# Weights shared by two token tiles, keys and values of two tiles together, output weights asked for later

## The edit

The blocks of x_m, z_m, k and v are listed in `wl` once for each pair of tiles, and the load of the next block follows the second tile's use: 12 blocks fewer are loaded. The recurrence's fills are written out one by one: x_m and the convolution of tile 1 come right after those of tile 0, z_m of tiles 0 and 1 stands in the first fill, keys and values of tiles 0 and 1 in the first and second, x_m of tiles 2 and 3 and z_m in the second and third, and all keys and values of tiles 2 and 3 in the last, ahead of km, vm, q and qc. The angles have two buffers. The second input tile is loaded at the start, and a tile's input buffer is given back after v instead of after z_m. The event `ldwo` moves from the end of the transposes of tile 3 to behind the projection of q of tile 1.

```diff
--- before.py
+++ after.py
@@ -115,11 +115,10 @@
 
     MM = 0.2147
     plan = []
-    wl = [("xm", 0, 0), ("xm", 1, 0), ("k", 0, 0), ("v", 0, 0)]
-    for j in range(4):
-        wl += [("zm", 0, j), ("zm", 1, j)]
-        if j < 3:
-            wl += [("xm", 0, j + 1), ("xm", 1, j + 1), ("k", 0, j + 1), ("v", 0, j + 1)]
+    twice = ("xm", "zm", "k", "v")
+    wl = []
+    for p in range(2):
+        wl += [("xm", 0, p), ("xm", 1, p), ("zm", 0, p), ("zm", 1, p), ("k", 0, p), ("v", 0, p)]
     wl += [("km", 0, 0), ("vm", 0, 0), ("q", 0, 0), ("qc", 0, 0)]
     for T in range(4):
         wl += [("za", 0, T), ("zc", 0, T)] + ([("q", 0, T + 1), ("qc", 0, T + 1)] if T < 3 else [])
@@ -130,8 +129,8 @@
 
         n = 2 * MM * (0.5 if kind == "km" else 1.0)
         ev = [(n, ("pj", kind, c, j, s)) for s in range(4)]
-        if c % 4 == min(4, last.get(kind, 4)) - 1:
-            g = wl.index((kind, c // 4, j))
+        if c % 4 == min(4, last.get(kind, 4)) - 1 and (kind not in twice or j % 2):
+            g = wl.index((kind, c // 4, j // 2 if kind in twice else j))
             if g + 3 < len(wl):
                 ev.append((0, ("ldw", g + 3)))
         return ev
@@ -142,40 +141,60 @@
     def unit(i, u):
         return [(4 * 0.06, ("U", i, u))]
 
-    def xm_conv(j):
-        ev = [(0, ("halo", j))] if j else []
-        for c in range(9):
-            if c < 8:
-                ev += tile("xm", c, j)
-            if c > 0:
-                ev.append((4 * MM, ("conv", c - 1, j)))
-        return ev
-
-    def kv(j, cs):
+    def xs(j, cs, convs=()):
+
         ev = []
         for c in cs:
-            ev += tile("k", c, j) + tile("v", c, j)
-        return ev + ([(0, ("kmr", j))] if cs[-1] == 3 else [])
-
-    def gates(j):
+            ev += tile("xm", c, j)
+            ev += [(4 * MM, ("conv", k, j)) for k in convs if k == c - 1]
+        return ev + [(4 * MM, ("conv", k, j)) for k in convs if k >= cs[-1]]
+
+    def gates(j, beside):
+
         ev = [(16 * 0.06, ("gate", j, ci)) for ci in range(4)] + [(0, ("gl", j))]
-        ev += tile("k", 0, j) + [(0.2, ("cum", j))]
+        ev += beside[0] + [(0.2, ("cum", j))]
         u = 0
-        for kind, c in (("v", 0), ("k", 1), ("v", 1)):
-            for e in tile(kind, c, j):
+        for more in beside[1:]:
+            for e in more:
                 ev.append(e)
                 if u < 6 and e[0]:
                     ev += unit(4 * j, u)
                     u += 1
         return ev
 
+    def half_tiles(kind, part, j):
+        return [e for c in range(4 * part, 4 * part + 4) for e in tile(kind, c, j)]
+
+    def kv(j, cs):
+        return [e for c in cs for e in tile("k", c, j) + tile("v", c, j)] + ([(0, ("kmr", j))] if 3 in cs else [])
+
+    def with_angles(ev, js):
+
+        steps = [s for j in js for s in [("trv", j, k) for k in range(4)] + [("tra", j)]]
+        n = len(ev) // len(steps)
+        out = []
+        for k, s in enumerate(steps):
+            out += ev[k * n:(k + 1) * n] + [(0, s)]
+        return out + ev[len(steps) * n:]
+
 
     first = [(0, ("G",))]
-    for e in xm_conv(0):
+    for e in xs(0, range(8), range(8)):
         first.append(e)
         if e[1][0] == "conv" and 3 <= e[1][1] < 7:
             first.append((0, ("trv", 0, e[1][1] - 3)))
-    plan += [e for _, e in first + [(0, ("ldx", 1)), (0, ("tra", 0))] + gates(0)]
+    first += [(0, ("tra", 0)), (0, ("halo", 1))]
+    plan += [e for _, e in first + gates(0, [tile("xm", 0, 1)] + [xs(1, (c,), (c - 1,)) for c in (1, 2, 3)])]
+
+
+    fills = [
+        xs(1, range(4, 8), range(3, 8)) + with_angles(tiles("zm", 0) + tiles("zm", 1), (1,)) + gates(1, [kv(0, (c,)) for c in (0, 1)]),
+        kv(0, (2, 3)) + [(0, ("ldx", 2))] + kv(1, range(4)) + [(0, ("ldx", 3)), (0, ("halo", 2))] + xs(2, range(8), range(8))
+        + [(0, ("halo", 3))] + gates(2, [tile("xm", c, 3) for c in range(4)]),
+        xs(3, range(4, 8)) + with_angles(tiles("zm", 2), (2, 3)) + [(4 * MM, ("conv", c, 3)) for c in range(8)] + half_tiles("zm", 0, 3)
+        + gates(3, [tile("zm", c, 3) for c in range(4, 8)]),
+        kv(2, range(4)) + [(0, ("ldx", 4)), (0, ("ldm",))] + kv(3, range(4)) + [(0, ("ldx", 5)), (0, ("trl", 0))]
+        + tiles("km", 0) + tiles("vm", 0) + tiles("q", 0) + tiles("qc", 0)]
 
 
     N = [(i, h) for i in range(16) for h in range(4)]
@@ -208,16 +227,7 @@
                     main.append((0.5, ("tr", j - 1, n - 3)))
                 if n == 7:
                     main.append((0, ("spill", j - 1)))
-        fill = kv(j, (2, 3)) + ([] if j < 3 else [(0, ("trl", 0)), (0, ("ldm",))])
-        for c in range(8):
-            fill += tile("zm", c, j)
-            if j < 3 and c % 2 == 1:
-                fill.append((0, ("trv", j + 1, c // 2)))
-        fill.append((0, ("ldx", j + 2)))
-        if j < 3:
-            fill += xm_conv(j + 1) + [(0, ("tra", j + 1))] + gates(j + 1)
-        else:
-            fill += tiles("km", 0) + tiles("vm", 0) + tiles("q", 0) + tiles("qc", 0)
+        fill = fills[j]
         plan += weave(main, fill)
     plan += [("num", 15, 3), ("bn", 15, 2), ("bn", 15, 3)]
 
@@ -252,7 +262,7 @@
         if T == 0:
             main += [(0, ("st1", 3)), (0, ("st2", 3)), (0, ("hn", 3, 0))]
             extra = [[(0.5, ("tr", 3, h))] + ([(0, ("hn", 3, h + 1))] if h < 3 else []) for h in range(4)]
-            extra[3] += [(0, ("spill", 3)), (0, ("ldln",)), (0, ("ldwo",)), (0, ("kmb",)), (0, ("ldcat", 0))]
+            extra[3] += [(0, ("spill", 3)), (0, ("ldln",)), (0, ("kmb",)), (0, ("ldcat", 0))]
         main += [(0.4, ("sc", idx)), (0.4, ("sc", idx + 1))]
         dens = []
         while idx < end:
@@ -272,7 +282,7 @@
         main += [(0.3, ("ot", g)) for _, g in dens]
         fill = []
         if T < 3:
-            fill += [(0, ("trl", T + 1))] + tiles("q", T + 1)
+            fill += [(0, ("trl", T + 1))] + tiles("q", T + 1) + [(0, ("ldwo",))] * (T == 0)
         else:
             fill.append((0, ("ldcat", 3)))
         sel = []
@@ -393,6 +403,7 @@
         POSI = view(78080, [P, 512], I32)
         TRIG = view(80128, [P, 1024], F32)
         COS, SIN = TRIG[:, 0:512], TRIG[:, 512:1024]
+        TRIGM = [TRIG, view(164272, [P, 1024], F32)]
 
         XM = [view(84224 + 8240 * s_, [P, 8, 515]) for s_ in range(2)]
         XC = [view(100704 + 8192 * s_, [P, 8, 512]) for s_ in range(2)]
@@ -478,7 +489,7 @@
         LN_S = float(np.log(SC256))
 
         def wslot(kind, c, j):
-            g = WL.index((kind, c // 4, j))
+            g = WL.index((kind, c // 4, j // 2 if kind in ("xm", "zm", "k", "v") else j))
             return g, g % 3
 
         def xslot(kind, j):
@@ -895,6 +906,7 @@
                     act.activation(out=XC[j % 2][:, c, :], in_=ps[BANK["conv", c, j]][:], func=AF.Silu, bias=convb[:, c:c + 1]).then_inc(*bank.freed(("conv", c, j)))
 
                 def sines(j):
+                    COS, SIN = TRIGM[j % 2][:, 0:512], TRIGM[j % 2][:, 512:1024]
                     w.wait_ge(*trig_v["c", j])
                     act.activation(out=SIN[0:64, :], in_=SIN[0:64, :], func=AF.Sin, scale=-TWO_PI).then_inc(*trig_a.inc("s0", j))
                     act.activation(out=SIN[64:128, :], in_=SIN[64:128, :], func=AF.Sin, scale=TWO_PI).then_inc(*trig_a.inc("s1", j))
@@ -974,6 +986,8 @@
                 def turn_out(g):
                     T, hh = divmod(g, 8)
                     w.wait_ge(*bank.is_full(("ot", g)))
+                    if T == 0:
+                        w.wait_ge(*d_trs[3])
                     if T >= 2:
                         w.wait_ge(*bank.is_full(("O", 4 * T - 5, 1)))
                     act.copy(CATHI[T % 2][:, hh + 4 if hh < 4 else hh - 4, :], ps[BANK["ot", g]][:].bitcast(BF16)[:, 0:512]).then_inc(*bank.freed(("ot", g)))
@@ -1029,11 +1043,12 @@
                 rots = []
 
                 def angles(j, part):
+                    COS, SIN = TRIGM[j % 2][:, 0:512], TRIGM[j % 2][:, 512:1024]
                     if part == 0:
-                        if j:
-                            w.wait_ge(*rot["k", 3, j - 1])
-                            w.wait_ge(*d_trs[j - 1])
-                        else:
+                        if j >= 2:
+                            w.wait_ge(*rot["k", 3, 1])
+                            w.wait_ge(*d_trs[1])
+                        elif j == 0:
                             w.wait_ge(*d_small["skip"])
                         w.wait_ge(*d_pos[j])
                         dve.tensor_copy(RT2, POSI).then_inc(*trig_v.inc("p", j))
@@ -1061,8 +1076,10 @@
                     key = (kind, c, j)
                     src = ps[BANK[key]]
                     if kind in ("q", "k"):
+                        COS, SIN = TRIG[:, 0:512], TRIG[:, 512:1024]
                         if kind == "k":
                             w.wait_ge(*trig_a["c", j])
+                            COS, SIN = TRIGM[j % 2][:, 0:512], TRIGM[j % 2][:, 512:1024]
                         else:
                             w.wait_ge(*d_trl[j])
```

(7 more changed lines are left out.)

## The program it belongs to

```python
x_m, z_m, q_a, k_a, v_a, z_a, q_c, z_c = split(x @ w_in)      # widths 1024, 1024, then six of 512
# 1. recurrence (mLSTM, 4 heads of 256)
x_conv = silu(causal_conv(x_m, 4 taps))
q_m, k_m = blockdiag(x_conv, wq), blockdiag(x_conv, wk)
v_m = blockdiag(x_m, wv)
gates = concat(q_m, k_m, v_m) @ w_gates + b_gates
h = layer_norm_per_head(mlstm(q_m, k_m, v_m, gates))
out_m = (h * norm_g + skip * x_conv) * silu(z_m)
# 2. block-sparse causal attention (4 heads of 128, blocks of 256, own block and top 3 of the past)
out_a = moba(rotary(q_a), rotary(k_a), v_a) * silu(z_a)
# 3. attention to 256 memory tokens
out_c = attention(q_c, mem @ w_mem_kv) * silu(z_c)
y = layer_norm(2 ** 0.25 * x + concat(out_m, out_a, out_c) @ w_out)
```

## Baseline

| | before |
|---|---|
| time, median of 3 (us) | 766.49 |
| the profiled execution's own time (us) | 768.55 |
| its span on the slowest core, core 1 (us) | 767.0 |
| spans of the 8 cores (us) | 749.2 to 767.0 |
| TensorE busy | 672.4 us (88%) |
| VectorE busy | 410.5 us (54%) |
| ScalarE busy | 357.9 us (47%) |
| GpSimd busy | 175.9 us (23%) |
| weight loads arena<-w_in | 39 in the list of DMA issues, 1024 KB each, median 12.5 us to landing |
| chain that ended last | TensorE 64%, DMA 14% (w_in alone 13%), VectorE 10%, issue 6% |

### Its profile

The page is one execution under the profiler, slowest core; times in us unless marked ns, Lnnn a source line. Parts: engine busy times, 40 slices in busy tenths (PEclk is TensorE's granted clock), DMA queues, the critical chain, the costliest instruction groups (busy, mean ns, idle before and its releaser), DMA issues.

```text
span 767.0 us, 14158 instructions; the slowest of 8 cores (749.2 to 767.0 us)
## 1 busy us (share of the span) xinstructions
PE 672.4 (88%) x4464; PEld 357.0 (47%) x4464; DVE 410.5 (54%) x950; ACT 357.9 (47%) x676; POOL 175.9 (23%) x215
## 2 busy tenths in 40 slices
PE   5989898989989997968777468999999999999895
PEld 5444455455545554634334124554444444444442
DVE  5238456986789678636074007751653422332356
ACT  0354357565756575624554223444544445555400
POOL 8014212463236324623162003000200000000000
PEclk9999899999999999989897769999999999999988
DMA  9987995389737955999979998327642140100132
GB/s 109 151 131 97 132 163 98 42 125 179 138 56 122 197 96 96 169 150 152 162 150 232 167 152 133 101 98 191 112 84 83 56 165 0 55 30 28 56 138 82
DMA packets 67287, 89.71 MB, mean 117 GB/s; under 512 B 6800, under 2 KB 58256, under 8 KB 66192
## 3 DMA queue, kind: packets, MB, share of 16 engines
q0 software_dynamic: 58288, 57.15, 52.1%
q1 hardware_dynamic: 8928, 31.66, 12.4%
HBM read 131.27 MB, written 14.68 MB: 190 GB/s over the span
## 4 chain that ended last, share of the span: by engine, by line
PE 64%; DMA 14%; DVE 10%; issue 6%; ACT 3%; POOL 3%; DVEq 0%; POOLq 0%; ACTq 0%; SPq 0%
PE ps L596 16%; PE ps L807 15%; DMA arena<-w_in 13%; PE ps L590 9%; PE ps L764 5%; PE ps L607 3%; PE ps L730 3%; PE ps L728 3%; DVE arena L1074 1%; DVE arena L1073 1%; PE ps L695 1%; PE ps L683 1%; POOL arena L1340 1%; POOL arena L1374 1%; PE ps L776 1%
## 5 line engine op out<-in xcount | busy, mean ns | idle before, releaser
L596 PE MATMUL ps<-arena 128*128 128x512 bf16 x896 | 252.0, 392 | 18.3 <-DMA arena<-w_in 13.5
L972 ACT ACTIVATE arena<-ps 128x512 bf16<-128x512 f32 (+1 forms) x176 | 100.3, 577 | 110.5 <-PE ps L730 53.7
L807 PE MATMUL ps<-arena 128*128 128x512 bf16 x512 | 129.3, 386 | 0.8 <-ACT arena L979 0.8
L596 PEld LDWEIGHTS ps<-arena 128*128 128x128 bf16 x896 | 81.7, 101 | 72.3 <-issue 28.5
L590 PE MATMUL ps<-arena 128*128 128x512 bf16 x384 | 93.5, 388 | 17.5 <-DMA arena<-w_in 17.1
L1340 POOL DMA_DIRECT2D arena<-w_in x43 | 39.0, 908 | 172.9 <-PE ps L596 111.9
L764 PE MATMUL ps<-arena 128*128 128x129 bf16 x672 | 68.0, 223 | 7.5 <-ACT arena L972 5.5
L807 PEld LDWEIGHTS ps<-arena 128*128 128x128 bf16 x512 | 46.1, 99 | 49.1 <-issue 9.6
L868 ACT ACTIVATE arena<-ps 128x512 bf16<-128x512 f32 x64 | 37.5, 595 | 61.9 <-PE ps L590 49.4
L764 PEld LDWEIGHTS ps<-arena 128*128 128x128 bf16 x672 | 46.7, 99 | 41.7 <-issue 22.6
L1151 DVE SCALAR_TENSOR_TENSOR arena<-arena,ps 128x257 f32<-128x257 f32 x120 | 52.5, 479 | 24.8 <-PE ps L683 23.1
(11 more groups left out here) (153 smaller groups left out, 956.8 us busy)
## 6 DMA issues: line engine op xcount, KB each, us to landing
arena<-w_in POOLq DMA_DIRECT2D x39, 1024.0 KB, 12.5
arena<-x SPq DMA_DIRECT2D x16, 512.0 KB, 3.9
y<-arena SPq DMA_DIRECT2D x16, 512.0 KB, 2.7
arena<-xT POOLq DMA_DIRECT2D x7, 1024.0 KB, 18.9
catm_s<-arena SPq DMA_DIRECT2D x4, 1024.0 KB, 7.7
arena<-w_out POOLq DMA_DIRECT2D x4, 1024.0 KB, 30.0
arena<-catm_s SPq DMA_DIRECT2D x4, 1024.0 KB, 8.1
trig_s<-arena SPq DMA_DIRECT2D x4, 512.0 KB, 7.5
```

Of the source, the lines that this page charges most:

```text
L596: mm = pe.matmul(ps[b][:], WR[sl][:, kc, cs], X[xslot(kind, j)[1]][:, kc, :], start=kc == 0, stop=kc == 7)
L807: mm = pe.matmul(ps[b][:], src, WO[:, kc, half * 512:(half + 1) * 512], start=kc == 0, stop=kc == 15)
L972: act.activation(out=E[:, idx % 4, lo:hi], in_=ps[BANK["s", idx]][:, lo:hi], func=AF.Exp, scale=SC128).then_inc(*bank.freed(("s", idx)))
```

## Expected

TensorE was taken to bound the kernel, with weights the largest single cause of its waits. From 766.5 us it took 10, 2 (clock) and 6 off and added 4 for the last recurrence stage: about 752 us, range 740 to 765.

## On the chip

Change in run time: +1.2%.

The kernel after takes 777.41 us, the median of 4 runs (777.03 to 779.42), against 766.57 us for the kernel before beside it (4 runs, 764.89 to 769.85). The ratio is 1.0123, with a 95% interval of 1.0093 to 1.0153: slower by about 1.2%. (Runs in which one die ran at a lower clock are left out of every ratio here, though the medians of the longer series still contain a few.)

The account below looks back on a forecast made before the run.

Parts of the forecast that it names:

- The output weights asked for after q: Around q of tile 1: z_c's 17.1 us wait nearly vanishes, 7 us return at the next queries; net 10 us, clock 2.
- 12 blocks need not come at all: Early recurrence stages: waits for weight blocks that are no longer loaded go, 6 us of the 13.5 us.
- The waits for the blocks of vm, q and qc: End of the recurrence: these waits stay, since their three slots come free as late as before; no gain counted.
- 12 us more on VectorE in the last recurrence stage: Six more rotations for the keys of two whole tiles; still fits, but not without waits, costing 4 us.
- The strongest way to the other side: Last recurrence stage, bound by VectorE and late blocks, loses 20 us; output-weight wait merely moves; 772 us. Slower by over 0.3%: 0.10.

## Afterwards

### Why the prediction was wrong

The kernel was forecast at 752 us, 14 us faster, and became 1.2% slower (777.41 us against 766.57). The loss has one main cause for which the forecast has no term, and two of its terms were mis-sized.

**The main cause: the angles of tiles 2 and 3 stand in one stretch.** The change gives the angles two buffers and computes those of tiles 2 and 3 beside the z_m projection of tile 2. There is still one buffer for positions, and those of tile 3 are asked for only when the sines of tile 2 are taken and spilled. VectorE then stands 3.9 to 6.0 us for a transfer (on all eight cores; in the kernel before on none), the masking of the recurrence's scores stands behind it in its queue, and TensorE stands for the bank: 4.9 us on the slowest core, 4.8 to 6.9 on the eight. It goes on at half clock: a granted clock of 0.50 from 235 to 240 us on the slowest core. Moving only the angles of tile 3 one step later, with TensorE's program untouched, brought the kernel from a ratio of 1.0123 (1.0093 to 1.0153) to 1.0017 (0.9989 to 1.0044), about 8 us. Fetching the positions ahead and leaving the angles side by side brought it to 1.0067 (1.0034 to 1.0099): roughly half of this loss is the transfer and what follows from it, and in the other half the angle operations themselves hold up the mask, for which TensorE still waited 2.39 us. The prediction put the regrouped angles at nothing and gave no reason; it counted VectorE's work in the last recurrence stage only.

**The output weights asked for after q: the wait for z_c "nearly vanishes", net about 10 us, and 2 us from the clock.** The wait at the z_c block did vanish, but 24.1 us came back at the queries of tile 2, not 7. The later request alone, put into the kernel before, gave a ratio of 0.998 (0.9956 to 1.0003); taken out of the kernel after, it left 776.42 us. This term of 12 us measured about nothing, and it is the largest miss of the sum. The prediction saw that the bytes are the same and the DMA engines full, and nevertheless let most of the wait go. The block that TensorE needs next stands behind 4 MB in either order, and the wait goes with it. With four weight loads left out ahead of them the wait was still 23.8 us.

**"12 blocks need not come at all": 6 us.** This was right for the early stages. Idle time of TensorE between the first step of the recurrence and the gate sums of tile 1 fell from 6.3 us to nothing.

**The waits for the blocks of vm, q and qc (memory values, first queries, memory queries) "stay, as their three slots come free as late as before".** This was wrong for vm. Two slots are held by the paired keys and values until the second tile is done, so vm is asked for at 327.1 us, where the kernel before asked at 312.6 us, and TensorE comes to it and waits 8.1 us. It is not only the delay by the angles: with the angles of tile 3 moved, vm is asked for at 318.6 us and waited for 8.3 us. Waits for weights from 300 us to the end of the recurrence were 8.1 + 4.5 us against 6.3. Idle time from the projection of the memory keys (km) to the end of the recurrence rose from 9.1 to 13.7 us, 4.6 us, and ate most of what the early stages had gained. Without the loads of km, vm, q and qc that idle time was 4.2 us. What the pairing saved fell where the DMA engines had room: their share was 0.09 from 290 to 310 us (0.77 before), and from 330 to 350 us 1.12 (1.15 before).

**12 us more on VectorE in the last recurrence stage, "I take 4 us off".** The sign was right, the place only partly. The twelve rotations of the last stage do not set its pace: without the four loads the recurrence ended 14.5 us earlier with all rotations in place. With the loads kept, but all keys at the very end, VectorE did begin to hold TensorE up. Of the 9.4 us by which idle time rose from the gate sums of tile 1 to km, 5.9 went with moving the angles; the remaining 3.5 us no run took apart.

Of the 25 us between forecast and measurement, then, 12 are the moved request, about 8 the angles and 4.6 the late blocks; this is an estimate, as the parts come from different runs and from the median core. The strongest way to the other side that the prediction named, a last stage held up by VectorE and by late blocks for 20 us, ends at 772 us, near the 777.41 us measured. That is luck: it had the late blocks and the moved request right, but the last stage lost 4.6 us and not 20, and the main cause is not in it. One thing stays open: with the angles apart the recurrence ends when it did before (357.9 against 358.1 us), yet the queries of tile 2 start 4.4 us later (455.0 against 450.6 us). Part of it is a wait for the z_c block of tile 0, 0.5 to 2.8 us on seven cores, where the kernel before has one of 0.6 us on a single core; the rest no run here shows.

### What to carry to other kernels

When a change regroups work on one engine, look at what the small engines do between its pieces: a single staging buffer that is refilled after use cost nothing here as long as its users stood far apart, and 3.9 to 6.0 us on VectorE, and TensorE behind it, when two of them became neighbours. Holding a weight block for two tiles saves bytes (12.6 MB here) but keeps its slot until the second tile is done, so count not the loads that go but the time at which the next block that is really waited for can be asked for. A wait on a full DMA queue did not go away by swapping two requests (17.1 us became 24.1), as something that was needed soon stood behind the large one in either order.

### What the runs showed of the hardware

The pause of TensorE cost more than its length. In the kernel after, TensorE's products before and after the pause (start, length, count, in brackets the idle time before it):

```profile
225.79 1.46 PE L607 MATMUL ps<-arena 128*128 128x512 bf16 x6 [1.27 <-DVE arena L1158]
227.09 0.28 PE L684 MATMUL ps<-arena 128*128 128x128 bf16 x2
...
235.62 1.01 PE L607 MATMUL ps<-arena 128*128 128x512 bf16 x2 [4.89 <-DVE arena L1158]
236.43 1.06 PE L717 MATMUL ps<-ident,arena 128*128 128x128 bf16 x8
237.71 2.34 PE L607 MATMUL ps<-arena 128*128 128x512 bf16 x5 [0.22 <-issue]
239.84 0.42 PE L684 MATMUL ps<-arena 128*128 128x128 bf16 x2
```

Six products started within 1.30 us before the pause (0.217 us each), five within 2.13 us after it (0.426 us each): half the pace, that is 1.2 GHz for 2.4. With the positions fetched ahead the longest pause there was 2.39 us on every core, and what followed it differed: the granted clock from 230 to 240 us was 1.00 on the slowest core and three others, and 0.83 on the other four. So a pause of the same length was followed by half clock on some cores and not on others. The Trainium skill, "TensorE: Matmul & The Clock Gate", Part 1, says that the array runs at one of these two clocks by how busy it has been; the trace of the kernel after agrees, with 0.426 and 0.217 us.

The angle operations did not have one duration. Two of them in the kernel after, for tile 2 and for tile 3 (start, length, instruction):

```profile
223.08 1.01 DVE L1066 TENSOR_SCALAR arena<-arena 128x512 f32<-128x512 f32 x1
224.20 1.19 DVE L1068 CAST arena<-arena 128x512 int32<-128x512 f32 x1
...
238.01 0.42 DVE L1066 TENSOR_SCALAR arena<-arena 128x512 f32<-128x512 f32 x1
238.53 0.43 DVE L1068 CAST arena<-arena 128x512 int32<-128x512 f32 x1
```

The first pair fell together with two multiplications of GpSimd and the copy after them, the second with none:

```profile
222.66 2.45 POOL L1404 TENSOR_TENSOR arena<-arena 128x512 bf16<-128x512 f32 x2 [5.43 <-DVE arena L1210]
225.05 0.81 POOL L1397 CAST arena<-arena 128x514 bf16<-128x514 f32 x1
```

So the same operation took 2.4 to 2.8 times as long beside GpSimd. It is so on all eight cores: the first of the two took 1.01 or 1.02 us beside GpSimd's multiplications (8 executions) and 0.41 to 0.43 us with GpSimd idle (24). This is part of the crowding that remained when the positions came early: the 1.01 and 1.19 us of the first two operations ahead of the mask there are 0.42 and 0.49 us where GpSimd is idle. The Trainium skill, "GPSIMD Engine Reference", section "1. Specifications", says that GpSimd's interfaces to SBUF are shared with VectorE, with contention when VectorE runs an instruction in a two-port mode or with two inputs in SBUF. This trace agrees in that VectorE is slower beside GpSimd, with 1.01 against 0.42 us and 1.19 against 0.43 us; in which mode these operations ran, no run here shows.
